# One decoder step on eight cores: order of the first loads, place of the first gate and of the memory keys, engine of one scaling, and stationary operand of the sample attention

**Profiler page.** The page is one execution under the profiler, slowest core; times in us unless marked ns, Lnnn a source line. Parts: engine busy times, 40 slices in busy tenths (PEclk is TensorE's granted clock), DMA queues, the critical chain, the costliest instruction groups (busy, mean ns, idle before and its releaser), DMA issues.

```text
span 969.5 us, 16932 instructions; the slowest of 8 cores (962.2 to 969.5 us)
## 1 busy us (share of the span) xinstructions
PE 894.3 (92%) x5884; PEld 528.6 (55%) x5911; DVE 414.3 (43%) x949; ACT 454.7 (47%) x807; POOL 174.5 (18%) x227
## 2 busy tenths in 40 slices
PE   1687999998899899999889999999999999999996
PEld 0464887786676533333335556655566556555564
DVE  2344645745745477665675113221121222223345
ACT  2244544645564556656556332333335333335543
POOL 2169346247455100000010000000000000000000
PEclk9988999999999999999999999999999999999999
DMA  7993745302113866556569303140043100001112
GB/s 149 185 197 57 136 127 87 131 24 66 34 57 60 153 185 184 143 158 169 175 114 164 72 1 61 27 88 1 1 87 50 38 1 1 1 1 77 77 77 121
DMA packets 27922, 85.73 MB, mean 88 GB/s; under 512 B 4256, under 2 KB 12736, under 8 KB 22848
## 3 DMA queue, kind: packets, MB, share of 16 engines
q0 software_dynamic: 9312, 42.03, 25.8%
q1 hardware_dynamic: 18528, 42.63, 12.9%
HBM read 113.34 MB, written 13.34 MB: 131 GB/s over the span
## 4 chain that ended last, share of the span: by engine, by line
PE 82%; DMA 5%; DVE 4%; ACT 4%; issue 3%; POOL 2%; DVEq 0%; ACTq 0%; POOLq 0%; SPq 0%
PE ps L363 77%; DMA wg<-wi_g 3%; DMA xT<-xp 2%; PE ps L585 1%; POOL wout L1688 1%; ACT sq L869 1%; PE ps L705 1%; ACT rst L869 1%; POOL rst L1681 1%; DVE hT L1294 1%; PE ps L832 1%; ACT ez L869 1%; PE ps L725 0%; ACT L869 0%; DVE yH L1294 0%
## 5 line engine op out<-in xcount | busy, mean ns | idle before, releaser
L363 PE MATMUL ps<-hfT,wup 128*128 128x452 bf16 (+1 forms) x1280 | 227.4, 338 | 0.4 <-DVE hfT L1294 0.4
L363 PE MATMUL ps<-a,wdn 128*128 128x452 bf16 (+1 forms) x1280 | 227.6, 337 | 0.0
L1621 DVE TENSOR_TENSOR xT<-ps,xT 128x452 f32<-128x452 f32 (+1 forms) x160 | 94.0, 588 | 297.5 <-PE ps L363 297.5
L363 PEld LDWEIGHTS ps<-hfT,wup 128*128 128x128 bf16 x1280 | 124.9, 98 | 99.0 <-issue 0.9
L363 PEld LDWEIGHTS ps<-a,wdn 128*128 128x128 bf16 x1280 | 124.2, 97 | 100.3
L869 ACT ACTIVATE rr<-ps 128x452 f32<-128x452 f32 (+1 forms) x160 | 82.0, 512 | 204.2 <-PE ps L363 203.7
L869 ACT ACTIVATE a<-rr 128x452 bf16<-128x452 f32 (+1 forms) x160 | 87.5, 547 | 14.9 <-ACT rr L869 0.4
L363 PE MATMUL ps<-ex,B 128*128 128x512 bf16 x248 | 59.9, 381 | 1.6 <-issue 0.7
L363 PE MATMUL ps<-hm,A 128*128 128x512 bf16 x248 | 57.2, 380 | 1.7 <-DVE hm L1294 1.2
L1294 DVE SCALAR_TENSOR_TENSOR junk<-Kt,qb 128x256 bf16<-128x256 f32 x128 | 45.6, 421 | 8.7 <-ACT qb L1137 5.2
L869 ACT ACTIVATE sq<-xT 128x1024 bf16<-128x1024 f32 (+1 forms) x38 | 45.0, 1222 | 5.1 <-DMA xT<-xp 5.1
(11 more groups left out here) (216 smaller groups left out, 1130.7 us busy)
## 6 DMA issues: line engine op xcount, KB each, us to landing
Kt<-ck SPq DMA_DIRECT2D x16, 1024.0 KB, 5.5
xT<-xp SPq DMA_DIRECT2D x8, 1024.0 KB, 10.5
Vb<-cv POOLq DMA_DIRECT2D x16, 512.0 KB, 7.2
wup<-w_up POOLq DMA_DIRECT2D x8, 1024.0 KB, 11.7
wdn<-w_down POOLq DMA_DIRECT2D x8, 1024.0 KB, 15.6
y_p<-yH SPq DMA_DIRECT2D x8, 904.0 KB, 3.6
wout<-w_out POOLq DMA_DIRECT2D x1, 2048.0 KB, 18.9
xT<-w_km POOLq DMA_DIRECT2D x1, 2048.0 KB, 16.6
```

Of the source, the lines that this page charges most:

```text
L363: i = e.matmul(out, lhsT=lhs[k], rhs=rhs[k], start=k == 0, stop=k == len(lhs) - 1)
L1621: e.tensor_tensor(out=xv, in0=ps[:, 0:n_], in1=xv, op=ALU.add).then_inc(*S.inc("ps_out_dve", ("dn", p_, b, ct)))
```

**Timings so far.**

- three runs: 969.51, 970.4 and 972.21 us, median 970.4
- profiled execution: 971.38 us
- its span, slowest core (core 4): 969.5 us; the eight cores 962.2 to 969.5 us
- PE busy: 894.3 us, 92% of the span
- DVE, ACT, POOL busy: 414.3, 454.7 and 174.5 us
- chain of waits, share of the span: PE 82%, DMA 5%, DVE 4%, ACT 4%, issue 3%, POOL 2%

**Task.**

```python
def _layer(x, pool_prefix, gla_state, mem_k, mem_v, ...):
    h = _rmsnorm(x, norm_mix_g)
    u, q, k, v, gate, f_low = jnp.split(h @ w_in, SPLITS, axis=-1)
    pool_out = _pool_mixer(...)                      # trailing means of u, a map per group, pool_scale
    log_f = jax.nn.log_sigmoid(f_low @ w_forget_up + b_forget) / GLA_GATE_NORM
    o, new_gla = _gla(q, k, v, log_f, gla_state)     # gated linear attention in chunks
    o = _rmsnorm(o, gla_norm_g) * jax.nn.silu(gate)
    x = x + jnp.concatenate([pool_out, o], -1) @ w_out
    hm = _rmsnorm(x, norm_mem_g)
    qm = (hm @ w_qm).reshape(b, t, MEM_HEADS, MEM_HEAD_DIM)
    s = jnp.einsum('bthd,bmhd->bhtm', qm, mem_k) * (MEM_HEAD_DIM ** -0.5)
    p = jax.nn.softmax(s, axis=-1)
    ctx = jnp.einsum('bhtm,bmhd->bthd', p, mem_v).reshape(b, t, D_MODEL)
    x = x + ctx @ w_om
    hf = _rmsnorm(x, norm_ffn_g)
    a = jax.nn.relu(hf @ w_up)
    return x + (a * a) @ w_down, ...
```

**Modification.** All in one edit:

- **Loads.** All the first loads go to POOL's queue, x0 to x3 and `memT` too, with no wait between them, in this order: x0, `wfl`, `wfu`, `wq`, `wk`, `idb`, x1, `wu_`, `wv`, x2, `wg`, `id48`, `wout`, `memT`, x3, `wkm`, `wvm`. The pooled rows of block 0 stand behind them all. SP keeps the constants and xs.
- **Gate of block 0.** `g(0)` moves from turn -1 to turn 0, behind `v(1)`.
- **Fold and memory norm** move behind the gate of block 1; on ACT their copies and the squares of `memT` likewise. DVE makes `mnT` at the end of turn 0.
- **Memory keys.** `mem_proj("mk")` moves from the end of turn 0 to turn 1, ahead of the gate of block 2, with its copies on ACT and DVE.
- **Scaling.** `gain_out` goes from POOL to DVE, ahead of DVE's fold copies.
- **Samples.** `s_sums`, `s_ctx` and `s_sel` become one `s_ctx`: the sums with the matrix of ones stationary, and 16 matmuls of one column with the values stationary, all into one PSUM tile. DVE makes reciprocal and product. ACT has no part in it; `cx`, `sel4` and `psT` are gone.

```diff
@@ sync_program @@
-            load_x(0)
             e.dma_start(out=gn[:], in_=gains).then_inc(*S.dma("gn", 0))
-            q.wait_ge(*S.at("x0", 0))
-            load_x(1)
             for dst, src in ((mask, c_mask), (invc, c_invcnt), (glag, gla_g), (psc, pscale), (wpf, w_poolT)):
                 e.dma_start(out=dst[:], in_=src).then_inc(*S.dma("consts", src.tensor.name))
-            q.wait_ge(*S.at("x1", 0))
-            load_x(2)
-            q.wait_ge(*S.at("x2", 0))
-            e.dma_start(out=memT[:], in_=memp).then_inc(*S.dma("memT", 0))
-            q.wait_ge(*S.at("memT", 0))
-            load_x(3)
             e.dma_start(out=xT[:, :, T:TT], in_=xs).then_inc(*S.dma("xs", 0))
@@ pe_program, the mixer's loop (act_program alike) @@
                 if b == 0:
-                    for gi in range(4):
-                        fold(gi, 0)
-                        fold(gi, 1)
-                    mem_norm()
+                    g(0, 0)
+                    g(0, 1)
                 kt(nx)
...
-                g(nx, 0)
-                g(nx, 1)
+                if b == 1:
+                    mem_proj("mk", wkm)
+                if b >= 0:
+                    g(nx, 0)
+                    g(nx, 1)
+                if b == 0:
+                    for gi in range(4):
+                        fold(gi, 0)
+                        fold(gi, 1)
+                    mem_norm()
...
-                if b == 0:
-                    mem_proj("mk", wkm)
@@ pe_program, attention @@
-            def s_sums(s):
-                ps = take(("ssum", s))
+            def s_ctx(s):
+
+                ps = take(("sctx", s))
                 p.wait_ge(*S.at("Ebf", s))
-                mms(ps[0:4, 0:1], [Ebf[:, s, mt, :] for mt in range(2)], [ones_bf[:, 0:1]] * 2).then_inc(*S.inc("ps_full", ("ssum", s)))
-
-            def s_ctx(s):
+                mms(ps[:, 8:12], [ones_bf[:]] * 2, [Ebf[:, s, mt, :] for mt in range(2)])
                 p.wait_ge(*S.at(f"V{s % 2}", s))
-                for half in range(2):
-                    ps = take(("sctx", s, half))
-                    mms(ps[0:4, :], [Ebf[:, s, mt, :] for mt in range(2)], [Vb[s % 2][:, mt, half * 512:(half + 1) * 512] for mt in range(2)]).then_inc(
-                        *S.inc("ps_full", ("sctx", s, half)))
-
-            def s_sel(s):
...
                 for c in range(8):
-                    m = e.matmul(psT[:, c * 16 + s:c * 16 + s + 1], lhsT=ctxs[s % 2][:, c * 128:(c + 1) * 128], rhs=sel4[:, c:c + 1], start=True, stop=True)
-                m.then_inc(*S.inc("sel", s))
+                    i = mms(ps[:, c:c + 1], [Vb[s % 2][:, mt, c * 128:(c + 1) * 128] for mt in range(2)], [Ebf[:, s, mt, c // 2:c // 2 + 1] for mt in range(2)])
+                i.then_inc(*S.inc("ps_full", ("sctx", s)))
@@ act_program, attention @@
-                    if it >= 1:
-                        s_ctx(it - 1)
@@ dve_program @@
-                if b == 0:
-                    scale_rows("nm", 1, memT, mnT, rstd[:], "mnT", 0)
+                if b == 1:
+                    for i in range(4):
+                        v.wait_ge(*S.at("ps_out_act", ("mk", i)))
+                        e.tensor_copy(out=mkT[:, 2 * i:2 * i + 2, :], in_=stg[i][:]).then_inc(*S.inc("mkT", i))
...
                 if b >= 0:
                     add_x(b, 3)
                 if b == 0:
-                    for i in range(4):
-                        v.wait_ge(*S.at("ps_out_act", ("mk", i)))
-                        e.tensor_copy(out=mkT[:, 2 * i:2 * i + 2, :], in_=stg[i][:]).then_inc(*S.inc("mkT", i))
+                    scale_rows("nm", 1, memT, mnT, rstd[:], "mnT", 0)
...
             def s_sums(s):
-                ps = take(("ssum", s))
-                e.reciprocal(out=rsum[:, s:s + 1], in_=ps[0:4, 0:1]).then_inc(*S.inc("ps_out_dve", ("ssum", s)))
-                S.also("rsum", s, "ps_out_dve", ("ssum", s))
+                ps = take(("sctx", s))
+                e.reciprocal(out=rsum[:, s, :], in_=ps[:, 8:12]).then_inc(*S.inc("rsum", s))
+                v.wait_ge(*S.at("rsum", s))
+                e.tensor_tensor(out=ctxTs[:, :, s].rearrange("p (h j) -> p h j", j=2), in0=ps[:, 0:8].rearrange("p (h j) -> p h j", j=2),
+                                in1=rsum[:, s, :].unsqueeze(2).broadcast_to([128, 4, 2]), op=ALU.mult).then_inc(*S.inc("ps_out_dve", ("sctx", s)))
```

More of the change, by code:

```diff
@@ L1066, in act_program @@
                 if b == 0:
-                    a.wait_ge(*S.at("memT", 0))
-                    sqr("m", memT[:], ("n", 2))
+                    g(0, 0)
+                    g(0, 1)
+                if b == 3:
+                    s_low()
+                if b == 1:
+                    for i in range(4):
+                        mem_out("mk", i)
+                if b >= 0:
+                    g(nx, 0)
+                    g(nx, 1)
+                if b == 0:
                     for gi in range(4):
@@ L1141, in s_exp @@
                 act(Ebf[:, s].rearrange("p m h -> p (m h)"), SC[:, s].rearrange("p m h -> p (m h)"), AF.Exp).then_inc(*S.inc("Ebf", s))
-            def s_ctx(s):
-                a.wait_ge(*S.at("rsum", s))
-                if s >= 2:
-                    a.wait_ge(*S.at("sel", s - 2))
-                for half in range(2):
-                    ps = take(("sctx", s, half))
-                    act(ctxs[s % 2][:, half * 512:(half + 1) * 512], ps[0:4, :], AF.Copy, scale=rsum[0:4, s:s + 1]).then_inc(*S.inc("ps_out_act", ("sctx", s, half)))
             b = NBLK - 1
@@ L1261, in act_program @@
             root3(3)
-            a.wait_ge(*S.at("sel", NS - 1))
-            e.copy(out=ctxTs[:], in_=psT[:, 0:128].rearrange("p (c s) -> p c s", c=8)).then_inc(*S.inc("ctxTs", 0))
             up(0, 0, 1)
@@ L1368, in mixed, with gain_out @@
                 e.tensor_tensor(out=mixO[:, :, tok], in0=ps, in1=rst2[:, :, tok], op=ALU.mult).then_inc(*S.inc("ps_out_dve", ("o", b, c)))
+            def gain_out():
+                v.wait_ge(*S.at("w_out", 0))
+                for hh in range(4):
+                    i = e.tensor_scalar(out=wout[:, 4 + hh, :], in0=wout[:, 4 + hh, :], scalar1=glag[:, hh:hh + 1], scalar2=None, op0=ALU.mult)
+                i.then_inc(*S.inc("wout_gain", 0))
             def add_x(b, j):
@@ L1681, in gates @@
                 e.tensor_tensor(out=rst2[:], in0=rst2[:], in1=sg[:], op=ALU.mult).then_inc(*S.inc("rg", b))
-            def gain_out():
-                g_.wait_ge(*S.at("consts", "w_poolT"))
-                g_.wait_ge(*S.at("w_out", 0))
-                for hh in range(4):
-                    i = e.tensor_scalar(out=wout[:, 4 + hh, :], in0=wout[:, 4 + hh, :], scalar1=glag[:, hh:hh + 1], scalar2=None, op0=ALU.mult)
-                i.then_inc(*S.inc("wout_gain", 0))
             def s_keys(i):
@@ L1703, in pool_program @@
             load(wq[:], wi_q, "w_q")
-            g_.wait_ge(*S.at("x0", 0))
             load(wk[:], wi_k, "w_k")
             load(idb[:], c_ident, "w_id")
-            g_.wait_ge(*S.at("x1", 0))
+            load_x(1)
             load(wu_[:], wi_u, "w_u")
             load(wv[:], wi_v, "w_v")
+            load_x(2)
             load(wg[:], wi_g, "w_g")
             load(id48[:], c_id48, "w_id16")
-            load(sel4[:], c_sel4, "w_sel4")
-            g_.wait_ge(*S.at("x2", 0))
             load(wout[:], w_out, "w_out")
+            load(memT[:], memp, "memT")
+            load_x(3)
+            load(wkm, w_km, "w_mk")
+            load(wvm, w_vm, "w_mv")
             pooled_rows(0, range(4))
             keep_u(0)
-            load(wkm, w_km, "w_mk")
             for b in range(NBLK - 1):
@@ L1732, in pool_program @@
                     keep_u(nx)
-                if b == 0:
-                    load(wvm, w_vm, "w_mv")
                 if b == 1:
@@ L1805, in _consts @@
     i = np.arange(128)[None, :]
-    sel4 = np.zeros((4, 8), np.float32)
-    for c in range(8):
-        sel4[c // 2, c] = 1.0
     invcnt = np.zeros((128, 4, 16), np.float32)
```

54 lines of the change are left out of this document (22 added, 32 removed).

**Estimate beforehand.** PE was taken as the bound, often idle in the first 107 us and full in the attention. Mixer 14.5 plus attention 15.1 gave 29.6 us off 971.4, so 941.8, median 940.8 us; range 932 to 955.

**After the run.** New time over old: 0.975, so faster.

The changed kernel takes **946.7 us** (median of 4 runs, 945.2 to 948.9) against 971.2 of the kernel before beside it: a ratio of 0.975, 95% interval 0.972 to 0.978, 24.5 us less. The forecast was 940.8 in a range of 932 to 955.

What follows compares the result with a forecast made beforehand.

Steps and rivals of the forecast that it cites:

- Loads: First weights and inputs: one ordered queue at 3.6 us per MB; waits for wu_ (4.7 us), wv (2.1) and wg (2.15) go.
- D: Rival at the start: POOL is held issuing the 17 loads, so the kernel is slower, 983 us; chance 0.05.
- C: Rival in the loads: the queue breaks its order or starts late, x0 and x1 slow; 948.0 us; chance 0.06.
- From block 2's sums to the fold: First block on PE: block 2's norm sums at 48.8 us, the fold's place at 59.1, gate and transposes done at 66.8.
- Scaling and fold: Before the first wo: DVE makes mixO from 65.8, scales in 3.4 us; first wo at 75.1 instead of 90.12.
- Turn 1: After the first wo: 2 us of stall at the masks, 1.5 us back from keys ahead of gate 2.
- The mixer: Everything ahead of the attention stage: gives 14.5 us in all.
- Eleven samples: Attention samples that PE bounds: 0.87 us saved each, the first without a selection, 9.3 us in all.
- A: Rival in the samples: short matmuls are paced by weight loads, 76 ns each, nothing saved; 953.4 us; chance 0.08.
- Last four: Last four attention samples, where PE waits for DVE and ACT: 5.5 us saved, 6.3 at most.
- The selection's 0.3: End of the attention: the last selection, off the way to the sums, gives 0.3 us.
- B: Rival ahead of the first wo: the gate chain replaces the load waits, wo at 84; 949.8 us; chance 0.09.

Runs made afterwards that it cites:

- e2: Changed kernel with DVE's h(2), the normalised input of block 2, put behind the scalings and fold copies: 942.4 us, ratio 0.971.
- e3: Changed kernel with the wout scalings ahead of h(2) and h(2) behind the fold copies on DVE: 939.0 us, ratio 0.968.
- e8: Changed kernel with six more unused matmuls per sample, among them pairs with 4-wide exponentials stationary: 953.1 us, ratio 0.981.
- e11: The edits of e9 and e10 together, on top of e3: 937.3 us, ratio 0.965.
- e1: Changed kernel with DVE's four wout scalings put ahead of its h(2): 944.8 us, ratio 0.973.
- e7: Changed kernel with the four wout scalings back on POOL, behind its product of gate and roots: 945.3 us, ratio 0.973.
- e9: e3 with memory-key sums behind PE's wo(0, 0), block 2's forget projection and gate behind wo(0, 2) and wo(0, 3): 941.6 us, ratio 0.969.
- e10: e3 with two pieces of block 0's h for the MLP moved on DVE in the last four samples: 937.9 us, ratio 0.966.

**Why the prediction was right, and where not.**

**Loads: right in kind, 1.6 to 3 us late.** The order of the queue, the removed waits and `wout` at 59.0 (60 said) are as forecast. x0 and x1 landed 1.6 and 3 us later than I had them, and u of block 0 started at 33.91, not at 31. That cost only 1 us at block 2's sums, by luck: the forecast took off the waits and left out that u had run at half clock behind them. Before:

```profile
36.09 5.32 PE L363 MATMUL ps<-hT,wu__57 128*128 128x256 bf16 x32 [4.68 <-DMA wu__57<-wi_u]
```

Without the wait it takes 3.66. D is out: each issue took 0.5 to 1.1 us, and none was held. C is out as a price: x1 was down before 25 us.

**From block 2's sums to the fold: right.** 48.8, 59.1 and 66.8 were forecast; 49.97, 59.33 and 66.54 came.

**Scaling and fold: this step failed.** The price of the scaling was good (3.1 us against 3.4). "From 65.8 DVE makes `mixO`" was wrong: DVE was in `h(2)`, which waits until PE has done gate 0, up to 69.81, and `mixO` came 4.0 us late, at 69.84. I had followed gate 0 on ACT and POOL, never the list of DVE for who else waits on it. The diff does not show it, since `h(2)` did not move; what it waits for did. The first `wo` came 5.4 us late, at 80.53, outside the 73 to 78 that I had named as a sign of being right. e2, with `h(2)` out of the way and all else in the forecast's order, gives back 3.9. The rest is the chain from `mixO` to `wo`, priced at 9.3 us and measured at 10.7, with the last fold tiles and the norm sums at 1.2 GHz. e3 gives back 7.6, more than was lost, as the scaling stands ahead there too, which the forecast did not have.

**Turn 1: the sum nearly right.** I had 0.5 us of loss; from the scores of block 1 to those of block 2 it was 34.13 and is 41.15, 7.02 more, with 7.0 us of keys that came in: nothing. The stall is 1.29 us, not 2. The mixer gave 9.8, not 14.5.

**Eleven samples: 12.2, not 9.3.** The new matmuls were priced rightly (0.46 us, 0.50 said). What they replaced was dearer than their own rows: each change to a narrow stationary and back slows its neighbours. In a step with norm sums the scores ahead of the short matmuls took 3.56 us and take 3.46, the norm sums 0.97 and 0.86, the sums of `ex` ahead of the selection 0.52 and 0.43. e8, which puts such stationaries back, shows the cause: 0.62 us for a step where their columns alone need 0.27. The 16 matmuls from `V`, each with a new 128x128 stationary and one column, take 25 ns each, so A is out. The Trainium skill, "TensorE: Matmul & The Clock Gate", Back-to-back issue gap, has about 81 ns for sustained pairs of weight load and matmul with 128 columns. These have one column, so the prediction's 1.46 us by that figure did not apply to them; eight products of 128 columns with alternating stationaries of 128x128 took 55 ns each in the changed kernel (54.56 to 55.00 us), less than the 81.

**Last four: 4.7, not 5.5**, with one `out` at half clock. The selection's 0.3 did not come on its own: the first up projection began behind a wait of 2.02 us and took 7.94 instead of 6.27. So 9.8 + 12.2 + 4.7 - 1.6 = 25.1 where the spans differ by 25.3. The forecast's two large errors, 4.7 too much in the mixer and 2.9 too little for the eleven samples, partly cancelled, which is luck; rivals A, C and D did not happen, and B's price (a longer chain ahead of `wo`) came about in part, by a link that neither B nor the forecast had: DVE's order.

**What to carry to other kernels.**

When a step is moved, list on every engine the instructions that wait for it or for its buffer, unmoved ones too, and see what stands behind them in order. A faster engine for one piece is worth nothing if its place in that engine's order is in front of something urgent: here the scaling took 3.1 us on DVE instead of 11.6 on POOL and still made the first `wo` 2.3 us later where it stood, and DVE's order alone was worth 7.4. And ask of each part what it is worth without the others: the moved gate, keys and scaling gave nothing with the old loads, and the ordered loads next to nothing with gate 0 in its old place.

**What the runs showed of the hardware.**

- **DVE is slower while POOL works.** Eight `scalar_tensor_tensor` of 128x256, one form throughout, take 3.25 us while POOL is idle (`mnT` in the changed kernel, e3, e11), 4.71 beside POOL's scaling, 5.55 beside its pooled rows (e3's `h(2)`), and 6.64 where the gate product runs too. Loads in flight don't explain it: 3.25 was measured with the DMA engines busy for 0.77 of the time (e3, 83.2 to 86.4), and 4.79 beside pooled rows with none (the changed kernel's `h(3)`, 101.28). The Trainium skill, "GPSIMD Engine Reference", Specifications, says that GpSimd shares its SBUF interfaces with VectorE; these rows agree, but no run took POOL's work away alone. In the changed kernel `h(2)` was in the way for twice the 3.25 us that its form takes alone.
- **A few us of idle are charged twice.** After waits of 2 to 3 us the next matmuls often ran at 1.2 GHz, which cost 0.83 us for eight sums and 1.7 us for an up projection; but not always (1.03 us for the sums at 49.97, behind 2.30 us of idle). The start of the up projections differs by core and run: on the slowest core of e1, e2, e3, e7, e9 and e10 the first up projections took 9.0 to 9.1 us and the second group 7.5 to 7.7, and 461.3 to 462.5 us passed from there to the end where others took 460. Some 3 us of a time are decided there, by chance as far as these runs tell.
